# Attention PV with the exponentials stationary: an encoder layer's attention stage on eight cores

## The chip, the cores and the metric

The kernel runs on the 8 NeuronCores of one Trainium2 chip, one batch element on each, without exchange between them. The metric is the device time of one execution in microseconds, that of the slowest core.

## What is computed

The reference is one encoder layer on x of 8 x 4096 x 1024: an adaLN-modulated RMSNorm, one input projection, attention (8 query heads, 2 key-value heads of 64) beside a bidirectional mLSTM (4 heads of 128), one output projection with a gated residual, then a SwiGLU FFN of 2816 with a gated residual and a last RMSNorm. The part that is changed is the attention:

```python
def one_block(q_blk):
    s = jnp.einsum('bkgqd,bksd->bkgqs', q_blk, kt).astype(jnp.float32) * scale
    p = jax.nn.softmax(s, axis=-1).astype(vt.dtype)
    return jnp.einsum('bkgqs,bksd->bkgqd', p, vt)

mix = jnp.concatenate([y_attn, y_mem], axis=-1) @ w_out[l]
```

## The kernel before

Each core goes through three stages, written by hand engine by engine, with semaphores between them. The order on each engine is that of the code.

**Stage 1** projects x, makes q, k and v with their norms and rotations, convolves for the mLSTM, and leaves in SBUF: KT (the keys, head dimension on the partitions, two heads of 64 one above the other), Vaug (V, tokens on the partitions: 32 tiles of 128 tokens x 2 heads x 64), and in DRAM what the mLSTM and attention read later.

**Stage 2** holds attention and mLSTM together. Attention has 32 pairs of query heads and blocks, numbered o (8 blocks of 512 queries, 4 pairs of heads). Each goes over 32 key tiles. One (o, key tile) is a g, 1024 in all; a T is two of them, 512 in all. For each g:

- `scores(g)` (L921, matmul on L931): two matmuls of keys x queries, one for each head of the pair (64 rows each, in the two row halves of the array), to the PSUM banks 0 and 1 or 2 and 3 (g % 2). They wait for exp(g-2), which reads the same banks.
- `exp(g)` on ScalarE (L1092): 128 x 1024 scores to bf16 in `PT[g % 6]`, key tokens on the partitions.
- `weigh(T)` (L947): for both g of T and both heads, V is stationary (64 columns, the heads in the column halves of the array) and 512 columns of PT stream. The outputs add up in bank 4, head dimension on the partitions, queries along the bank.
- `count(T)` (L959): the denominators. A stationary of ones, 32 columns, is put against the same PT, four matmuls in the four column quarters, to bank 6.

TensorE's order is `scores(2T+3)`, `weigh(T)`, `scores(2T+4)`, `count(T)`, and then a fill of the mLSTM, by `fill_at(T)`: in turn "both" (the second step of one item and the first of the next, up to seven matmuls of 128 or 129 columns), "none" and "third" (a table `third`: eight transposes for keys or outputs, or a row or column of the adaLN matrix product). The fills use banks 5 and 7.

At the end of each o (T % 16 == 15) `out_copies(o)` (L1123) on DVE copies bank 4 to Osb and bank 6 to dsb. SP sends four rows of dsb to DRAM and reads them back over the partitions (`gather_den`, L782, at T % 16 == 0), DVE adds and inverts (`reciprocals`, L1111, at T % 16 == 7, in the trace L1113 and L1115), SP writes the result and reads it back broadcast over 64 partitions each (`spread_rec`, L735), GpSimd multiplies it onto Osb (`scale_y`, L851, at T % 16 == 14), and SP stores the result to mix_s (`store_y`, L744). At T = 497 SP waits for the mLSTM's last outputs and loads the first FFN weights and two tiles of x; at T = 498 GpSimd starts to load w_down. From T = 495 on, first_proj puts one matmul of the output projection in each T.

**Stage 3** (`*_stage5`) is the rest of the output projection (`out_proj`, L1398), norm, turn (L1429, L1408) and the FFN over eight blocks of 512 tokens (L1443, L1449, L1419).

## Time and profile before

| | |
|---|---|
| median of 3 runs | 2565.46 us (lowest 2562.02) |
| span of the profiled execution, slowest core (core 3) | 2555.7 us |
| spans of all cores | 2545.0 to 2555.7 us |
| instructions | 45348 |
| TensorE busy | 2406.2 us, 94% |
| ScalarE busy | 1372.5 us, 54% |
| VectorE (DVE) busy | 1046.5 us, 41% |
| GpSimd busy | 483.8 us, 19% |
| from the first exponential's start to the last one's | 490.9 to 1480.8 us |

No time of the profiled execution as a whole is given beside its span; the median of the runs stands 9.8 us above the span. The busy shares are over the whole span, whose stages have different limits. A busy TensorE is not TensorE at its peak: matmuls overlap, and a matmul's own duration (220 to 400 ns) holds a latency that the next one does not wait for. What it costs the next one is seen in the starts. In the rows, PE is TensorE, PEld its weight loads, ACT ScalarE, SPq the queue of SyncE that issues DMAs.

### The profile page before, as it was taken

How to read it: one execution, taken by the hardware profiler on the slowest of the kernel's cores; microseconds unless marked ns; L12 is line 12 of the kernel's file. 1: busy time of each engine (PE TensorE's matmuls, PEld its weight loads, DVE VectorE, ACT ScalarE, POOL GpSimd, SP SyncE). 2: the span in 40 equal slices, each digit the busy share in tenths (PEclk: the TensorE clock that was granted, in tenths of full speed). 3: DMA queues.
4: the chain of work that ended last, by engine and by line, in shares of the span. 5: the costliest groups of instructions: out<-in, count | busy, mean ns of one | idle time of the engine just before them, and what ended most of it. 6: DMA issues, size and time to landing. Idle time of an engine off the chain costs nothing.

```text
span 2555.7 us, 45348 instructions; the slowest of 8 cores (2545.0 to 2555.7 us)
## 1 busy us (share of the span) xinstructions
PE 2406.2 (94%) x14870; PEld 1020.0 (40%) x14870; DVE 1046.5 (41%) x1957; ACT 1372.5 (54%) x1739; POOL 483.8 (19%) x755
## 2 busy tenths in 40 slices
PE   3899999899999999999999989999999999999996
PEld 1444444322333333333333234444444444444442
DVE  1765665211255555555444332424242424151412
ACT  0345544799999999999999931212121212121210
POOL 1332332101133342332322200101010101010100
PEclk8899999999999999999999989999999999999998
DMA  9522231412454553443321365343434353525241
GB/s 170 144 85 81 88 106 42 116 33 60 82 104 84 95 95 87 62 113 80 69 68 43 59 158 144 108 144 116 149 111 153 107 157 104 161 98 167 90 142 42
DMA packets 154515, 262.87 MB, mean 103 GB/s; under 512 B 32496, under 2 KB 68592, under 8 KB 153072
## 3 DMA queue, kind: packets, MB, share of 16 engines
q1 hardware_dynamic: 135296, 205.30, 27.7%
q0 software_dynamic: 18992, 54.67, 11.9%
q8 instruction: 128, 2.10, 0.3%
q14 instruction: 99, 0.81, 0.1%
HBM read 251.21 MB, written 58.11 MB: 121 GB/s over the span
## 4 chain that ended last, share of the span: by engine, by line
PE 63%; ACT 24%; issue 6%; DMA 3%; DVE 2%; ACTq 1%; SPq 0%; POOL 0%; DVEq 0%; POOLq 0%
ACT s_PT L1092 22%; PE psall L1443 12%; PE psall L1449 12%; PE psall L1419 12%; PE psall L368 6%; PE psall L1398 4%; PE psall L931 3%; PE psall L947 3%; PE psall L386 2%; PE psall L399 2%; PE psall L375 2%; PE psall L959 2%; DMA s_xt<-x 1%; DMA s_x<-x 1%; PE psall L404 1%
## 5 line engine op out<-in xcount | busy, mean ns | idle before, releaser
L1092 ACT ACTIVATE s_PT<-psall 128x1024 bf16<-128x1024 f32 x1024 | 959.7, 1047 | 30.2 <-PE psall L931 21.2
L931 PE MATMUL psall<-s_q_t,s_KT 64*128 64x512 bf16 x2048 | 401.4, 383 | 48.9 <-ACT s_PT L1092 31.4
L1495 ACT ACTIVATE s_sg<-psall 128x512 f32<-128x512 f32 x176 | 104.9, 596 | 469.0 <-PE psall L1443 469.0
L1443 PE MATMUL psall<-s_KT,s_wgt 128*128 128x512 bf16 x1408 | 334.3, 380 | 2.6 <-ACT s_KT L1482 2.6
L1449 PE MATMUL psall<-s_KT,s_wut 128*128 128x512 bf16 x1408 | 333.9, 380 | 0.0
L947 PE MATMUL psall<-s_PT,s_Vaug 128*64 128x512 bf16 x2048 | 320.1, 392 | 1.0
L1419 PE MATMUL psall<-s_wdT,s_hid 128*128 128x512 bf16 x1408 | 309.8, 379 | 0.9 <-DVE s_hid L1562 0.9
L1562 DVE TENSOR_TENSOR s_hid<-s_sg,psall 128x512 bf16<-128x512 f32 x176 | 121.0, 687 | 455.5 <-PE psall L1449 455.4
L931 PEld LDWEIGHTS psall<-s_q_t,s_KT 64*128 64x128 bf16 x2048 | 115.2, 92 | 366.3 <-issue 343.8
L959 PE MATMUL psall<-s_PT,s_ones_b 128*32 128x512 bf16 x2048 | 205.2, 390 | 2.6 <-issue 2.6
L1443 PEld LDWEIGHTS psall<-s_KT,s_wgt 128*128 128x128 bf16 x1408 | 138.0, 98 | 169.7 <-issue 4.7
L1449 PEld LDWEIGHTS psall<-s_KT,s_wut 128*128 128x128 bf16 x1408 | 138.1, 98 | 167.4 <-issue 2.2
L1419 PEld LDWEIGHTS psall<-s_wdT,s_hid 128*128 128x128 bf16 x1408 | 137.4, 98 | 165.6 <-issue 1.4
L878 POOL TENSOR_SCALAR s_Cf<-s_Pf,s_EG 128x129 bf16<-128x129 f32 x124 | 89.0, 718 | 495.9 <-DVE s_Pf L1152 439.5
L368 PE MATMUL psall<-s_hT,s_win 128*128 128x512 bf16 x768 | 173.1, 382 | 3.3 <-ACT s_so_st L506 3.3
L1169 DVE COPY s_Hraw<-psall 128x258 f32<-128x258 f32 x128 | 54.6, 426 | 254.1 <-PE psall L1008 235.5
L1349 POOL TENSOR_SCALAR s_ss<-s_ss 128x1 f32<-128x1 f32 x32 | 5.9, 185 | 671.0 <-ACT s_junk L1475 671.0
L947 PEld LDWEIGHTS psall<-s_PT,s_Vaug 128*64 128x64 bf16 x2048 | 72.5, 108 | 117.9 <-issue 117.9
L1398 PE MATMUL psall<-s_wo,s_mb 128*128 128x512 bf16 x496 | 113.5, 383 | 1.9 <-DVE s_Osb L1128 1.9
L1475 ACT ACTIVATE s_junk<-s_x 128x1024 bf16<-128x1024 f32 x32 | 33.8, 1057 | 147.6 <-DVE s_x L1513 147.6
L368 PEld LDWEIGHTS psall<-s_hT,s_win 128*128 128x128 bf16 x768 | 75.2, 99 | 93.8 <-issue 9.8
L959 PEld LDWEIGHTS psall<-s_PT,s_ones_b 128*32 128x32 bf16 x2048 | 52.4, 92 | 119.6 <-issue 119.6
(177 smaller groups left out, 2532.7 us busy)
## 6 DMA issues: line engine op xcount, KB each, us to landing
s_wgt<-wg_s SPq DMA_DIRECT2D x176, 256.0 KB, 2.7
s_wut<-wu_s SPq DMA_DIRECT2D x176, 256.0 KB, 2.7
s_xt<-x SPq DMA_DIRECT2D x62, 512.0 KB, 6.9
s_xt<-w_ada POOLq DMA_DIRECT2D x32, 256.0 KB, 5.4
s_rb<-rec_s SPq DMA_DIRECT2D x64, 128.0 KB
s_QK<-qk_s SPq DMA_DIRECT2D x32, 256.0 KB, 6.4
s_mb<-mix_s SPq DMA_DIRECT2D x8, 1024.0 KB, 5.9
out<-s_Osb POOLq DMA_DIRECT2D x16, 512.0 KB, 3.1
```

The source lines that it names most:

```text
L368: mm = pe.matmul(ps[4 + n % 2][:, :], win[:, k, FMC + f * 128:FMC + (f + 1) * 128], hT[tb % 2][:, k, :], start=(k == 0), stop=(k == 7))
L878: pool.tensor_scalar(Cf[:, (i + 1) % 4, :], Pf[i % 2][:], EG[:, 0, i, j:j + 1], 0.0, op0=ALU.mult, op1=ALU.add).then_inc(pool_cf, 1)
L931: mm = pe.matmul(ps[2 * sl + e][:, :], KT[hp:hp + 64, kt * 128:(kt + 1) * 128], q_t[qb % 2][hp:hp + 64, pr, :], start=True, stop=True)
L947: mm = pe.matmul(ps[4][64 * e:64 * e + 64, :], Vaug[:, kt, e, :], PT[g % 6][:, e * 512:(e + 1) * 512], start=(kt == 0), stop=(kt == 31))
L959: mm = pe.matmul(ps[6][32 * r:32 * r + 32, :], ones_b[:], PT[g % 6][:, e * 512:(e + 1) * 512], start=(T % 16 == 0), stop=(T % 16 == 15))
L1092: act.activation(out=PT[g % 6][:], in_=psall[:, sl * 1024:(sl + 1) * 1024], func=AF.Exp, scale=0.125).then_inc(act_exp, 1)
L1398: mm = pe.matmul(ps[bank][:, :], mb[:, k, ti * 128:(ti + 1) * 128], wo[:, k, hf_ * 512:(hf_ + 1) * 512], start=(k == 0), stop=(k == 7))
L1419: mm = pe.matmul(ps[4 + hf_][:, :], hid[:, j, ti * 128:(ti + 1) * 128], wdT[:, j, hf_ * 512:(hf_ + 1) * 512], start=(j == 0), stop=(j == N ...
L1443: mm = pe.matmul(bg[:, :], wgt[n % 4][:, k * 128:(k + 1) * 128], h2T[:, k, :], start=(k == 0), stop=(k == 7))
L1449: mm = pe.matmul(bu[:, :], wut[n % 4][:, k * 128:(k + 1) * 128], h2T[:, k, :], start=(k == 0), stop=(k == 7))
L1495: act.activation(out=sg[n % 2][:], in_=ps[2 * (j % 2)][:, :], func=AF.Silu).then_inc(act_sg, 1)
L1562: dve.tensor_tensor(out=hid[:, j, :], in0=sg[n % 2][:], in1=ps[2 * (j % 2) + 1][:, :], op=ALU.mult).then_inc(dve_hid, 1)
```

## The change

The matmuls of PV are turned round. The 128 x 128 blocks of PT (128 key tokens x 128 queries) are now the stationary operand, and V with a column of ones, 65 columns, streams: for each g eight matmuls, two heads by four groups of 128 queries. The outputs are token-major (queries on the partitions), 4 x 65 columns in bank 4 for the one head and in bank 6 for the other; the 65th column is the denominator. `count`, the ones stationary, and everything that took the denominators through DRAM are gone, and so is `scale_y` on GpSimd. `weigh` now takes a g and stands twice in each T. DVE copies both banks (`out_copies`, 260 columns each), inverts and multiplies per query at T % 16 == 1 (`normed`), TensorE turns the result in four transposes in a free "third" slot (`turn_o`, placed from four T after the end of the o on), DVE copies it to yst (`turned_o`), and SP stores it two T later. ScalarE's exp(g) waits for PV of g-6 by `pe_PV`. `Vaug` grows from 64 to 65 columns for each head.

```diff
-            Vaug = sb(pm, "Vaug", [128, NT, 2, 64], BF16)
+            Vaug = sb(pm, "Vaug", [128, NT, 2, 65], BF16)
...
+                    pool.memset(Vaug[:, :, :, 64:65], 1.0).then_inc(pool_vone, 1)
...
+                for o in range(31):
+                    T = 16 * (o + 1) + 4
+                    while fill_at(T)[0] != "third" or fill_at(T)[1] in third or (T >= FP and fill_at(T)[1] % 2):
+                        T += 1
+                    third[fill_at(T)[1]] = ("turn_o", o)
+                    store_at[T + 2] = o
...
-                        if T >= 16 and T % 16 == 0:
-                            gather_den(T // 16 - 1)
-                        if T >= 16 and T % 16 == 7:
-                            spread_rec(T // 16 - 1)
-                        if T >= 16 and T % 16 == 15 and T < NS - 1:
-                            store_y(T // 16 - 1)
+                        if T in store_at:
+                            store_y(store_at[T])
...
-                        if T >= 16 and T % 16 == 14 and T < NS - 16:
-                            scale_y(T // 16 - 1)
...
+                def turn_o(o, bank):
+                    pe.wait_ge(dve_ytok, o + 1)
+                    for qs in range(4):
+                        tr = pe.transpose(bank[:, qs * 128:(qs + 1) * 128], ytok[o % 2][:, qs].rearrange("p e d -> p (e d)"), ident[:])
+                    tr.then_inc(pe_oT, 1)
...
-                        if T % 16 == 0 and o >= 1:
-                            pe.wait_ge(dve_osb, o)
-                        for g in (2 * T, 2 * T + 1):
-                            kt = g % 32
-                            for e in range(2):
-                                mm = pe.matmul(ps[4][64 * e:64 * e + 64, :], Vaug[:, kt, e, :], PT[g % 6][:, e * 512:(e + 1) * 512], start=(kt == 0), stop=(kt == 31))
+                        for e in range(2):
+                            if kt == 0 and o:
+                                pe.wait_ge(dve_osb, 2 * o - 1 + e)
...
+                            for qs in range(4):
+                                mm = pe.matmul(ps[4 + 2 * e][:, qs * 65:(qs + 1) * 65], PT[g % 6][:, e * 512 + qs * 128:e * 512 + (qs + 1) * 128],
+                                               Vaug[:, kt, e, :], start=(kt == 0 and qs == 0), stop=(kt == 31), skip_group_check=True)
                         mm.then_inc(pe_PV, 1)
...
                         scores(2 * T + 3)
-                        weigh(T)
+                        weigh(2 * T)
                         scores(2 * T + 4)
-                        count(T)
+                        weigh(2 * T + 1)
...
-                        if T >= 3:
-                            act.wait_ge(pe_den, T - 2)
+                        if g >= 6:
+                            act.wait_ge(pe_PV, g - 5)
...
+                def out_copies(o):
+                    dve.wait_ge(pe_PV, 32 * (o + 1))
+                    if o >= 2:
+                        dve.wait_ge(dve_ytok, o - 1)
+                    for e in range(2):
+                        dve.tensor_copy(Osb2[:, o % 2, e], ps[4 + 2 * e][:, 0:260].rearrange("p (q d) -> p q d", q=4)).then_inc(dve_osb, 1)
+
+                def normed(o):
+                    dve.wait_ge(dve_osb, 2 * o + 2)
+                    dve.reciprocal(rec[o % 2][:], Osb2[:, o % 2, :, :, 64:65]).then_inc(dve_rec, 1)
...
+                def turned_o(o, bank):
+                    dve.wait_ge(pe_oT, o + 1)
+                    if o >= 2:
+                        dve.wait_ge(yst_out[o % 2], 16 * (o // 2))
+                    dve.tensor_copy(yst[o % 2][:], bank[:, 0:512]).then_inc(dve_yst, 1)
...
-                        if T >= 16 and T % 16 == 7:
-                            reciprocals(T // 16 - 1)
+                        if T >= 16 and T % 16 == 1:
+                            normed(T // 16 - 1)
...
-                    store_y(30)
-                    spread_rec(31)
-                    store_y(31)
...
-                    for tt in range(1, 4):
+                    out_proj(1)
+                    turn_o(31, psb[0])
+                    for tt in range(2, 4):
                         out_proj(tt)
```

TensorE before, one T and the next one's beginning in the middle of stage 2 (a row is an instruction, or a run of equal ones; psall is PSUM, s_PT the exponentials, s_q_t the queries, s_ones_b the ones):

```order
L931 MATMUL psall<-s_q_t,s_KT 128x512 x2
L947 MATMUL psall<-s_PT,s_Vaug 64x512 x4
L931 MATMUL psall<-s_q_t,s_KT 128x512 x2
L959 MATMUL psall<-s_PT,s_ones_b 32x512 x4
L1003 MATMUL psall<-s_Vo,s_Sm 128x129
L1005 MATMUL psall<-s_Cf,s_QK 128x129
L1006 MATMUL psall<-s_Vo,s_Sm 128x129
L1008 MATMUL psall<-s_Cb,s_QK 128x129
L981 MATMUL psall<-s_QK 128x128
```

And the same place of the changed kernel:

```order
L909 MATMUL psall<-s_q_t,s_KT 128x512 x2
L928 MATMUL psall<-s_Vaug,s_PT 128x65 x8
L909 MATMUL psall<-s_q_t,s_KT 128x512 x2
L928 MATMUL psall<-s_Vaug,s_PT 128x65 x8
L973 MATMUL psall<-s_Vo,s_Sm 128x129
L975 MATMUL psall<-s_Cf,s_QK 128x129
L976 MATMUL psall<-s_Vo,s_Sm 128x129
L978 MATMUL psall<-s_Cb,s_QK 128x129
L951 MATMUL psall<-s_QK 128x128
```

Four PV matmuls in one place and four counts in the other have become eight PV matmuls in each; scores and fills stand where they stood.

SP before, at the end of stage 2 (the two last outputs of the mLSTM, mix_s<-s_y; then the denominators of o = 30, and from L1322 the first loads for the FFN):

```order
L778 DMA mix_s<-s_y 128x1024
L747 DMA mix_s<-s_yst 128x512
L785 DMA den_s<-s_dsb 1x512 x4
L790 DMA s_den<-den_s 64x2x8 x2
L1322 DMA s_wgt<-wg_s 128x1024
L1325 DMA s_wut<-wu_s 128x1024
```

And the changed kernel there, to the load of x:

```order
L744 DMA mix_s<-s_yst 128x512
L775 DMA mix_s<-s_y 128x1024
L1305 DMA s_wgt<-wg_s 128x1024
L1308 DMA s_wut<-wu_s 128x1024
L1305 DMA s_wgt<-wg_s 128x1024
L1308 DMA s_wut<-wu_s 128x1024
L1305 DMA s_wgt<-wg_s 128x1024
L1308 DMA s_wut<-wu_s 128x1024
L1305 DMA s_wgt<-wg_s 128x1024
L1308 DMA s_wut<-wu_s 128x1024
L1296 DMA s_x<-x 128x1024 x2
```

The six DMAs of the denominators between the mLSTM's last output and the FFN's first weights are gone.

## Rows read from the trace of the kernel before

**Rows 1.** The page, part 1: busy us (share of the span) xinstructions

```profile
PE 2406.2 (94%) x14870; PEld 1020.0 (40%) x14870; DVE 1046.5 (41%) x1957; ACT 1372.5 (54%) x1739; POOL 483.8 (19%) x755
```

**Rows 2.** The exponentials' line: duration ns min/median/max, first and last start us

```profile
L1092 ACT ACTIVATE s_PT<-psall x1024: 1006/1030/1142, 490.9 to 1480.8; 128x1024 bf16<-128x1024 f32 x171
```

**Rows 3.** Windows, exponentials alone: us, ACT busy (x), clock, DMA share, GB/s

```profile
900.00:1000.00 100.00, 94.76 (x102) 1.00 0.47 84
...
1300.00:1400.00 100.00, 99.51 (x107) 1.00 0.19 52
```

**Rows 4.** Chain of waits near 1450 us: start us, us, what

```profile
1447.07 0.34 PE psall L931 x2
...
1447.55 0.77 ACT s_PT L1092
...
1448.47 0.69 ACT s_PT L1092
...
1451.18 1.06 ACT s_PT L1092
...
1452.38 0.37 PE psall L931
```

**Rows 5.** Timeline of TensorE: start us, us, engine, line, operation, out<-in, count

```profile
903.00 0.62 PE L1026 MATMUL psall<-s_ident,s_Kb 128*128 128x128 bf16 x8
...
926.11 1.89 PE L121 MATMUL psall<-s_xt,s_cond 128*1 128x512 bf16 x8
927.94 0.39 PE L931 MATMUL psall<-s_q_t,s_KT 64*128 64x512 bf16 x2
...
928.81 0.39 PE L931 MATMUL psall<-s_q_t,s_KT 64*128 64x512 bf16 x2
929.13 0.40 PE L959 MATMUL psall<-s_PT,s_ones_b 128*32 128x512 bf16 x4
929.46 0.23 PE L1003 MATMUL psall<-s_Vo,s_Sm 128*128 128x129 bf16 x1
...
929.97 0.39 PE L931 MATMUL psall<-s_q_t,s_KT 64*128 64x512 bf16 x2
...
933.24 1.05 PE L127 MATMUL psall<-s_ones_f,s_mrow 1*128 1x1 f32 x8
```

**Rows 6.** Timeline of weight loads, windows 902.990:902.998 and 903.005:903.02

```profile
903.00 0.10 PEld L1026 LDWEIGHTS psall<-s_ident,s_Kb 128*128 128x128 bf16 x1 [0.23 <-issue]
...
903.00 0.11 PEld L1026 LDWEIGHTS psall<-s_ident,s_Kb 128*128 128x128 bf16 x2 [0.23 <-issue]
```

**Rows 7.** Groups of DVE by form, 486 to 1486: busy us, mean ns | idle before

```profile
L1169 DVE COPY s_Hraw<-psall 128x258 f32<-128x258 f32 x128 | 54.6, 426 | 254.1 <-PE psall L1008 235.5 <-PE psall L1006 18.6
...
L1128 DVE COPY s_Osb<-psall 128x512 f32<-128x512 f32 x32 | 22.1, 689 | 28.2 <-PE psall L947 28.1
```

**Rows 8.** Chain of waits, 1430 to 1512 us

```profile
1456.51 6.12 DMA den_s<-s_dsb
...
1468.72 29.47 DMA s_x<-x
```

**Rows 9.** Timeline of TensorE at the start of stage 3

```profile
1484.81 12.21 PE L1398 MATMUL psall<-s_wo,s_mb 128*128 128x512 bf16 x48 [1.87 <-DVE s_Osb L1128]
...
1510.65 1.87 PE L1443 MATMUL psall<-s_KT,s_wgt 128*128 128x512 bf16 x4 [2.60 <-ACT s_KT L1482]
```

**Rows 10.** Windows: us, PE, PEld, DVE, ACT, POOL busy (x), clock, DMA share, GB/s

```profile
1096.00:1100.00 4.00, 4.00 (x27) 1.15 (x25) 2.59 (x6) 2.41 (x3) 2.09 (x3) 0.59 0.08 13
```

**Rows 11.** Timeline of TensorE in that window

```profile
1097.79 0.61 PE L931 MATMUL psall<-s_q_t,s_KT 64*128 64x512 bf16 x2
1098.32 0.62 PE L959 MATMUL psall<-s_PT,s_ones_b 128*32 128x512 bf16 x4
```

More of the change, by code:

```diff
@@ L619, in build @@
                 xt5 = sb(p2, "xt5", [128, 2048], F32)
-                Osb2 = sb(p2, "Osb", [128, 1024], F32)
-                dsb2 = sb(p2, "dsb", [128, 1024], F32)
-                rb2 = sb(p2, "rb", [128, 1024], F32)
-                den = [sb(p2, "den%d" % i, [128, 2, 8], F32) for i in range(2)]
+                Osb2 = sb(p2, "Osb", [128, 2, 2, 4, 65], F32)
+                x2b = sb(p2, "x2b", [128, 1024], F32)
+                rec = [sb(p2, "rec%d" % i, [128, 2, 4, 1], F32) for i in range(2)]
+                ytok = [sb(p2, "ytok%d" % i, [128, 4, 2, 64], BF16) for i in range(2)]
                 yst = [sb(p2, "yst%d" % i, [128, 512], BF16) for i in range(2)]
                 wa2 = xt5.bitcast(BF16)[:, :].rearrange("p (k n) -> p k n", k=8)
-                Osb, dsb, rb = ([t[:, i * 512:(i + 1) * 512] for i in range(2)] for t in (Osb2, dsb2, rb2))
+                Oflat = Osb2[:].rearrange("p o e q d -> p (o e q d)")
                 pA = p2.enter_context(ExitStack())
@@ L682, in build @@
                     third[8 * (n - 1) + 1] = ("ada_col", n)
-                kt_order = [v for k, v in sorted(third.items()) if v[0] in ("kt_b", "kt_f")]
-                kt_place = {v: m for m, v in enumerate(kt_order)}
                 def fill_at(T):
@@ L692, in fill_at @@
                     return "third", NI + t - 3 * NI - 1
+                store_at = {}
+                for o in range(31):
[4 more added lines that the diff above has]
+                    store_at[T + 2] = o
+                kt_order = [v for k, v in sorted(third.items()) if v[0] in ("kt_b", "kt_f")]
+                kt_place = {v: m for m, v in enumerate(kt_order)}
                 def fin_item(T):
@@ L778, in store_y4 @@
                         sp.dma_start(out=mix_s[512 + j * 128:512 + (j + 1) * 128, q * 1024:(q + 1) * 1024], in_=y4[og % 2][:]).then_inc(y4_out[og % 2], 16)
-                    def gather_den(o):
-                        sp.wait_ge(dve_dsb, o + 1)
-                        for r in range(4):
-                            sp.dma_start(out=den_s[o % 2, r:r + 1, :], in_=dsb[o % 2][32 * r:32 * r + 1, :]).then_inc(den_w, 16)
-                        sp.wait_ge(den_w, 64 * (o + 1))
-                        if o >= 2:
-                            sp.wait_ge(rec_w, 16 * (o - 1))
-                        for e in range(2):
-                            sp.dma_start(out=den[o % 2][64 * e:64 * e + 64], in_=den_s[o % 2, 2 * e:2 * e + 2].rearrange("r (p j) -> p r j", j=8)).then_inc(den_r, 16)
                     for i in range(4):
@@ L848, in sp_stage2 @@
                             store_y4((I - 15) // 8 - 4)
-                    gather_den(31)
-                def scale_y(o):
-                    pool.wait_ge(rec_r, 32 * (o + 1))
-                    if o >= 2:
-                        pool.wait_ge(yst_out[o % 2], 16 * (o // 2))
-                    pool.tensor_tensor(out=yst[o % 2][:], in0=Osb[o % 2][:], in1=rb[o % 2][:], op=ALU.mult).then_inc(pool_yst, 1)
                 def pool_stage2():
@@ L951, in count @@
-                    def count(T):
-                        if T == 0:
-                            pe.wait_ge(act_gate, 5)
-                            pe.wait_ge(dve_gate, 2)
-                        if T % 16 == 0 and T:
-                            pe.wait_ge(dve_dsb, T // 16)
-                        for r in range(4):
-                            e, g = r // 2, 2 * T + r % 2
-                            mm = pe.matmul(ps[6][32 * r:32 * r + 32, :], ones_b[:], PT[g % 6][:, e * 512:(e + 1) * 512], start=(T % 16 == 0), stop=(T % 16 == 15))
-                        mm.then_inc(pe_den, 1)
+                        if g >= 2 * NS - 2:
+                            pe.wait_ge(act_exp, g + 1)
@@ L1340, in sp_stage5 @@
                             load_w(n)
+                            if n == 8:
+                                store_y(31)
                         if tb + 1 < NB:
```

83 lines of the change are left out of this document (35 added, 48 removed).

## Prediction

> **What bounds the kernel now.** I read the page's busy table first, then the exponentials by themselves, then one item of work on TensorE, then the seam between attention and FFN. TensorE is busy 94% of the span and ScalarE 54% [rows 1], but those are averages over three stages. In the attention stage 1024 exponentials start between 490.9 and 1480.8 us [rows 2], and with its tail the stage takes 991 us. ScalarE is all but full there: 94.76 of the 100 us from 900 on, 99.51 from 1300 on, and the same engine gets through 102 exponentials in the first window and 107 in the second [rows 3]. So at 1300 it sets the pace alone, and at 900 something else holds it now and then.
>
> The pace when nothing holds it is in the chain of waits, where exponentials follow each other: they start at 1447.55, 1448.47 and, three later, 1451.18, which is 0.92 and then 0.90 us apart [rows 4]. I take 0.91: 1024 x 0.91 = 932 us is ScalarE's floor. The stage is 59 us above it, and only this excess is for sale.
>
> Who holds it? Scores g go into the PSUM pair that exp g-2 reads. From the start of an exp to the scores that wait for it is 1452.38 - 1451.18 = 1.20 us; from scores to their exp 1447.55 - 1447.07 = 0.48, a little more with both matmuls [rows 4]: together 1.70. Two exponentials give 1.81, so TensorE may be 0.10 us late, no more. What counts is the distance from one pair of scores to the next, which I call a step; it should stay under 0.91 + 0.10. A step with PV is 928.81 - 927.94 = 0.87 [rows 5]. A step with the counts and the seven mLSTM matmuls is 929.97 - 928.81 = 1.16; the one with the adaLN row is 1.83 for that alone. After a step of 0.87 no reserve is left, so each 1.16 costs ScalarE about 0.20. There are some 85 such steps, 23 with six matmuls, 46 with eight transposes (about 0.25 each), 8 adaLN rows (1.4 each) and 8 adaLN columns (0.65 each): 17 + 3 + 12 + 11 + 5 = 48, and about 10 us of single stops and the start.
>
> **What the change removes and adds on TensorE.** Out go 2 PV and 2 count matmuls for each exp, in come 8 of 65 columns, each with its own 128-column weights. The price p of one is the crux, and no row shows it.
> - Low end: a stream of 512 columns takes 929.46 - 929.13 = 0.33 us with the change of shape behind it; 0.10 of that is the change (below), so 0.22 to 0.23 is the stream, and 65/512 of it 28 ns.
> - High end: eight transposes, 128 columns on 128-column weights, take 0.62 us, of which one alone is 0.23 [rows 5]: (0.62 - 0.23)/7 = 56 ns. As those stream twice the columns, 56 is a bound if the weight load is hidden at all; if it were as long as a 128-column stream and not hidden, p would be 56 + 27 = 83.
> - Which? The second weight load of such a run: one load in the window up to 902.998, two by 903.02 with the span of both only 0.01 longer [rows 6]. So the second load started some 10 to 15 ns after the first, when the array's spare set of weights was free again. A load of that length hides under a stream of 27 ns. I take p = 30 ns.
>
> The return from 128x128 to the scores' 64x128 shape costs 0.10: the fill at 929.46 takes 0.51 for seven matmuls at 0.056 = 0.39 [rows 5]. Scores to PV is 0.32 as scores to counts is now (929.13 - 928.81). So a step becomes 0.32 + 8 x 0.030 + 0.10 = 0.66, against 0.87 and 0.65. The fills are 128x128 already, so the change of shape between counts and fill goes: with seven matmuls 0.66 + 0.39 = 1.05, with eight transposes 0.66 + 0.45 = 1.11. As every step before them is now 0.66, each starts with the full reserve of 0.10, and costs 1.05 - 1.01 = 0.04 or 0.10. The adaLN fills keep their price: what is saved at the counts (0.33 against 0.24) is spent on entering another shape, so 8 x 1.45 and 8 x 0.65.
>
> **What it costs elsewhere.** DVE loses two copies of 0.69 and two small operations for each head pair, and gets two copies of 260 columns (0.43 each, as the 258-column one; both kinds in [rows 7]), a reciprocal (0.2), the scaling (about 0.7, like a 512-column operation) and the copy after the turn (0.7): +0.7 us x 32 = 22 us more in an engine that idles more than half of the stage. GpSimd loses 32 scalings. Four transposes for each pair of heads make a step of 0.88, free. All DMAs of the denominators go; they were off the path except at the seam.
>
> The new exposure is the edge between head pairs. The last PV's result is ready about 0.2 us after its stream; DVE needs 0.43 + 0.35 for the two copies; Counted from the scores before the last PV: PV ends its stream at 0.56, the copies are done at about 1.2 and 1.6; TensorE's next scores start at 0.91 and end at 1.23, so it stops at the second bank for some 0.3, and the scores after that start at about 1.8, where ScalarE wants them (2 x 0.91). Behind that waiting matmul stand the next scores, and ScalarE behind them. When DVE still has a 1.2 us operation in hand, the delay shows: about 6 of 31 edges x 0.6 = 4 us. Both ends: 0 to 25 (0.8 at all 31).
>
> **Sum for the stage.** 932 + 85 x 0.04 + 46 x 0.10 + 12 + 5 + 4 (edges) + 4 (start and single stops) = 964, that is -27.
>
> **The seam.** TensorE's first FFN matmul comes at 1510.65, out_proj ran from 1484.81 [rows 9]. The chain goes through the load of x that is issued at 1468.72 and lands 29.47 us later, and ahead of it through a wait of 6.12 us for the denominators' write [rows 8]. Both the wait and the small reads queued before the weights go, so x comes some 8 us earlier. Late next is out_proj itself: 1484.81 + 12.21 = 1497.0 [rows 9]. Behind the landing at 1498.2 come 12.4 us today; of them some 2 belong to the tile whose load was late and drop out, which leaves 1497.0 + 10.4 = 1507.4. So -3 (0 to -6). The four transposes of the last pair (0.3) are inside. FFN and projections do not change.
>
> -27 - 3 = -30. The profiled span of 2555.7 becomes 2526. The median of the runs is 2565.5, 9.8 above the span, which I take as what lies around it: **2535.5 us**.
>
> **Rivals.**
> 1. The load is only partly hidden, p = 45 to 56. For it: the only 128-column runs in the trace are at 56 and nothing shows them faster. Against: the pair of loads of rows 6. At 56 a step is 0.87 and fills are 1.26 and 1.32; 85 x 0.27 + 23 x 0.2 + 46 x 0.32 + 20 = 63, stage 1004 with the rest, and 2575. At 45 the same way 2556.
> 2. The slower side: the load is not hidden, p = 83. TensorE becomes the bound everywhere: a step is 0.32 + 0.66 + 0.10 = 1.08, x 1024 = 1106, plus fills of about 100 (1390 short matmuls at 0.056, the adaLN fills): 1207, +216, so 2778. It decides from p = 0.063, where the stage reaches 1044. For it: a long unbroken stream of such pairs is nowhere in the trace. The Trainium skill, "TensorE: Matmul & The Clock Gate", section "Back-to-back issue gap", says just this, that sustained pairs of load and matmul with 128 columns run about 81 ns apart; by it the sum would be near this rival's. Against it the trace has 56 in runs of eight.
> 3. The granted clock falls. TensorE will idle more in each step. After one of today's single stops it was 0.59 in the 4 us from 1096 [rows 10], that is 1.2 GHz for most of it, and scores to counts took 0.53 instead of 0.32 [rows 11]. A step would be 0.53 + 8 x 0.054 + 0.1 = 1.07, fills double: about +300, 2860, if it held for the stage. Against: each idle is now only 0.2 to 0.3 us.
> 4. DVE is late at most edges: +21, 2556. For it: DVE's operations of 1.2 us stand in line before the copies. Against: it idles between items.
> 5. The faster side: edges and fills cost nothing and the pace is 0.904 throughout: 926 + 17 + 4 = 947, with -6 at the seam 2515 or a little less.
>
> **How the numbers follow.** Forecast 0.64 (its own range 2520 to 2550). Rivals 1 and 4 together 0.19, rival 2 0.08, rival 3 0.03, rival 5 0.06. The range for 8 in 10 reaches down to rival 5 and up past rival 1: 2510 to 2578. Two per cent is about what a measurement of this kernel can tell from no change, here 2514 and 2617: faster 0.05 (the outer part of rival 5), slower 0.11 (rivals 2 and 3), within 0.84.
>
> **What would show it.** Eight PV matmuls in a row spanning about 0.43 us with the tail (0.2 + 7 x 0.030): right; 0.6 or more: rival 1; 0.8: rival 2. Exponentials at 105 or more in each 100 us between 700 and 1000; the attention stage 955 to 975 long; waits of ScalarE for scores mostly at the adaLN fills; PV waiting for the Osb copies under 1 us at an edge; the load of x landing before out_proj ends; clock at 1.00 through the stage. The forecast is wrong if the PV steps are over 0.91, or if the stage shrinks and the FFN start does not move with it.

## The result and the profile after

| | before | after |
|---|---|---|
| median of 20 executions each, us | 2564.47 | 2573.15 |
| range, us | 2559.22 to 2921.74 | 2560.03 to 2832.74 |
| ratio after to before, 95% interval | | 1.0032 (1.0016 to 1.0048) |
| the profiled execution, us | 2565.46 | 2577.08 |
| its span (slowest core), us | 2555.7 | 2575.5 |

Forecast were 2535.5 us and a range of 2510 to 2578. The measured median lies in the range, on the wrong side of the kernel before: a small loss where a gain of 30 us was forecast. In some executions one die or one pair of cores runs at a lower clock for a while; ratios leave the die-wide ones out, and where the others move a median, I compare the length of the attention stage in the trace instead.

The page of the kernel after: the span, part 1, one queue of part 3 and two groups of part 5 (busy us, mean ns of one, idle before and its releaser).

```profile
span 2575.5 us, 53353 instructions; the slowest of 8 cores (2541.3 to 2575.5 us)
...
PE 2334.7 (91%) x19094; PEld 1207.3 (47%) x19094; DVE 1052.4 (41%) x1988; ACT 1370.7 (53%) x1739; POOL 446.8 (17%) x724
...
q8 instruction: 161, 2.64, 0.4%
...
L1066 ACT ACTIVATE s_PT<-psall 128x1024 bf16<-128x1024 f32 x1024 | 957.2, 1052 | 57.5 <-PE psall L909 47.9
```

TensorE is busy 72 us less than in [rows 1], as meant, with 4224 more matmuls. The spans of the cores, 2541 to 2576, lie 34 us apart.

What of the steps was foreseen can be read on core 7, which was little disturbed (timeline of TensorE: start us, us, line, out<-in, count; L909 are the scores, L928 is PV, L1002 the transposes of K):

```profile
902.31 0.39 PE L909 MATMUL psall<-s_q_t,s_KT 64*128 64x512 bf16 x2 [0.22 <-ACT s_PT L1066]
902.63 0.42 PE L928 MATMUL psall<-s_Vaug,s_PT 128*128 128x65 bf16 x8
903.22 0.39 PE L909 MATMUL psall<-s_q_t,s_KT 64*128 64x512 bf16 x2 [0.17 <-ACT s_PT L1066]
903.54 0.42 PE L928 MATMUL psall<-s_Vaug,s_PT 128*128 128x65 bf16 x8
903.80 0.61 PE L1002 MATMUL psall<-s_ident,s_QK 128*128 128x128 bf16 x8
904.34 0.39 PE L909 MATMUL psall<-s_q_t,s_KT 64*128 64x512 bf16 x2
```

Eight PV matmuls span 0.42 us, so p is (0.42 - 0.20)/7 = 31 ns against the 30 taken. The plain step idles 0.17 to 0.22 us for ScalarE at its end, and the step with eight transposes is 904.34 - 903.22 = 1.12 against 1.11. TensorE isn't ScalarE's bound in a plain step any more. Yet ScalarE gets through fewer exponentials (windows of core 3: us, PE, PEld, DVE, ACT, POOL busy (x), clock, DMA share, GB/s):

```profile
800.00:900.00 100.00, 86.93 (x1134) 52.19 (x1133) 50.72 (x121) 88.75 (x95) 32.13 (x50) 0.95 0.50 83
900.00:1000.00 100.00, 86.90 (x1164) 52.53 (x1164) 52.12 (x125) 90.19 (x97) 31.80 (x50) 0.97 0.48 77
...
1100.00:1200.00 100.00, 81.40 (x1084) 48.62 (x1084) 48.00 (x116) 86.57 (x92) 26.02 (x41) 0.90 0.41 89
...
1300.00:1400.00 100.00, 87.49 (x1232) 52.40 (x1230) 48.79 (x115) 99.44 (x108) 23.30 (x28) 1.00 0.15 35
```

The count behind ACT is that of the exponentials: 97 from 900 on where [rows 3] have 102, and 92 from 1100 on, at a clock of 0.90. From 1300 on, where few transfers run (DMA share 0.15), ScalarE is full. What TensorE itself waits for in the stage, core 3, 490 to 1508 us (line waited at, releaser, us in total, times, longest us):

```profile
PE psall L909 <- ACT s_PT L1066: 105.4, 511, 4.3
PE psall L928 <- issue: 17.8, 7, 5.6
PE psall L909 <- issue: 4.4, 1, 4.4
PE psall L928 <- DVE s_Osb L1090: 2.6, 14, 0.2
```

The first row is the wished-for idling, in 511 small pieces. The edges between head pairs, which I feared, cost 0.2 us at 14 places. But eight times, 22 us in all, TensorE stopped with nothing to wait for: "issue". One of these places, again core 3:

```profile
861.22 0.39 PE L909 MATMUL psall<-s_q_t,s_KT 64*128 64x512 bf16 x2
861.54 0.33 PE L928 MATMUL psall<-s_Vaug,s_PT 128*128 128x65 bf16 x5
865.03 0.27 PE L928 MATMUL psall<-s_Vaug,s_PT 128*128 128x65 bf16 x3 [3.16 <-issue]
...
866.49 0.62 PE L928 MATMUL psall<-s_Vaug,s_PT 128*128 128x65 bf16 x8
```

The stop, 3.16 us before 865.03, falls in the middle of a group of eight matmuls that wait for no semaphore between them. It looks as if TensorE had run out of instructions. (The last line, a group behind it, has 0.62 us in place of 0.42; below.) TensorE's instruction queue is in the table of DMA queues (q8: packets, MB, share; a second instruction queue, q14, has smaller packets and hardly changed). Nothing of it starts from 858 to 861.9; from 861.9 to 865 there is this:

```profile
q8 instruction: 1, 0.02, 1.9%
```

It is a packet of 2.64 MB/161 = 16.4 KB; it starts at 862.5, the one before had started at 844.2. Each took 0.92 us: the packet came late, it was not slow. The 4224 added matmuls with their 4224 weight loads are 8448 instructions, and the queue has 161 - 128 = 33 packets more than before (128 on its page): 8448/33 = 256 instructions in each. The Trainium skill ("Perfetto Trace Analysis", section "The 4-stage abstract model") says that an instruction has 64 bytes; 256 of them are 16.4 KB, and the trace agrees.

After the stop the granted clock is down for some 3 us (windows of core 3, columns as above):

```profile
865.50:868.50 3.00, 3.00 (x32) 1.79 (x31) 0.01 (x1) 1.97 (x2) 0.00 (x0) 0.54 0.87 171
869.50:872.50 3.00, 2.64 (x41) 1.62 (x39) 2.45 (x8) 2.96 (x4) 0.73 (x2) 1.00 0.00 0
```

To add this up over all cores I took, from each core's trace, the 1023 distances between starts of neighbouring exponentials, subtracted 0.912 us from each, and summed the rest by what TensorE did in between; a distance over 1 us too long (0.6 where no adaLN fill explains it) counts as a stop, with what ScalarE loses in the lower clock right behind it. Mean over the eight cores, us:

```
                      stage   seven/six  transposes  adaLN  steps without  stops (range
                      length  matmuls                       a fill         over cores)
before                988.5   22.3       10.2        16.4   0.1             4.4 (2 to 6)
after                1000.0   11.7        6.3        17.6   5.1            24.0 (12 to 40)
after, other chip     998.5   11.7        6.3        17.6   4.8            22.7 (9 to 38)
```

The fills gave back 14.5 us. The stops took 19.6 and the steps without a fill 5.0, and since the kernel ends with its slowest core, the scatter between cores counts too.

A stop of this table is any long distance between exponentials, and not every one is a late instruction. Sorted by what ended the wait, the mean core of the kernel after has (in brackets the kernel before):

- 9.1 us (0.8) of TensorE's issue waits, like the one above;
- 8.3 us (0.9) in which ScalarE idles although the scores that it waits for are recorded as run: their signal came late;
- 2.6 us (2.0) of one wait for DVE near the end of the stage, on every core of both kernels;
- 3.6 us (0.7) of steps in the lower clock behind a stop, and 0.3 us (0.1) of waits for a load.

The second kind on core 1 (TensorE, then ScalarE), and the third on core 3:

```profile
1071.45 0.39 PE L909 MATMUL psall<-s_q_t,s_KT 64*128 64x512 bf16 x2 [0.17 <-ACT s_PT L1066]
...
1072.52 0.39 PE L909 MATMUL psall<-s_q_t,s_KT 64*128 64x512 bf16 x2
...
1073.28 0.39 PE L909 MATMUL psall<-s_q_t,s_KT 64*128 64x512 bf16 x2
1073.61 0.42 PE L928 MATMUL psall<-s_Vaug,s_PT 128*128 128x65 bf16 x8
1078.14 0.61 PE L909 MATMUL psall<-s_q_t,s_KT 64*128 64x512 bf16 x2 [4.12 <-ACT s_PT L1066]
```

```profile
1076.97 2.96 ACT L1066 ACTIVATE s_PT<-psall 128x1024 bf16<-128x1024 f32 x3 [3.84 <-remote]
```

```profile
1472.17 0.61 PE L1007 MATMUL psall<-s_ident,s_hn 128*128 128x128 bf16 x8 [1.98 <-DVE s_hn L1218]
```

TensorE had instructions here: it ran both pairs of scores and then waited for ScalarE, whose exponential starts 4 us late. All waits of this kind but one of 0.8 us begin between 1067 and 1096 us, and the cores issue their 4-byte stores (experiment 2) between 1061.7 and 1081.5 us.

The seam became shorter as forecast. Line by line on core 3 (instructions: duration ns min/median/max, first and last start us), out_proj and the first FFN matmuls:

```profile
L1376 PE MATMUL psall<-s_wo,s_mb x48: 376/379/634, 1510.2 to 1522.2; 128*128 128x512 bf16 x48
...
L1424 PE MATMUL psall<-s_KT,s_wgt x31: 379/379/634, 1531.9 to 1545.0; 128*128 128x512 bf16 x31
```

The FFN starts 9.3 us behind out_proj's end (1522.6), where it was 13.6 in [rows 9]. From the last exponential's end to the first FFN weight load it is 28.0 us before and 23.2 after, mean of the cores.

### The profile page after: what moved, and what is told of

It is laid out like the page before. It is cut to its first block, busy times and chain, and to the rows that moved or that the text cites. A ratio compares the mean times of both kernels' runs of the same rounds, so it can differ in the third digit from the quotient of the medians.

```text
span 2575.5 us, 53353 instructions; the slowest of 8 cores (2541.3 to 2575.5 us)
## 1 busy us (share of the span) xinstructions
PE 2334.7 (91%) x19094; PEld 1207.3 (47%) x19094; DVE 1052.4 (41%) x1988; ACT 1370.7 (53%) x1739; POOL 446.8 (17%) x724
## 3 DMA queue, kind: packets, MB, share of 16 engines
q0 software_dynamic: 18992, 54.67, 11.7%
q8 instruction: 161, 2.64, 0.4%
## 4 chain that ended last, share of the span: by engine, by line
PE 65%; ACT 22%; issue 7%; DVE 3%; DMA 1%; ACTq 0%; POOL 0%; another core or an unknown queue 0%; SPq 0%; DVEq 0%; POOLq 0%
ACT s_PT L1066 20%; PE psall L1424 12%; PE psall L1397 12%; PE psall L1430 12%; PE psall L367 5%; PE psall L928 5%; PE psall L909 5%; PE psall L1376 4%; PE psall L385 2%; PE psall L398 2%; PE psall L374 2%; DMA s_xt<-x 1%; PE psall L403 1%; PE psall L118 1%; PE psall L339 1%
## 5 line engine op out<-in xcount | busy, mean ns | idle before, releaser
L909 PE MATMUL psall<-s_q_t,s_KT 64*128 64x512 bf16 x2048 | 407.5, 387 | 119.0 <-ACT s_PT L1066 105.4
L928 PE MATMUL psall<-s_Vaug,s_PT 128*128 128x65 bf16 x8192 | 440.3, 196 | 23.8 <-issue 17.8
L928 PEld LDWEIGHTS psall<-s_Vaug,s_PT 128*128 128x128 bf16 x8192 | 312.9, 98 | 266.2 <-issue 261.5
L909 PEld LDWEIGHTS psall<-s_q_t,s_KT 64*128 64x128 bf16 x2048 | 119.3, 93 | 219.2 <-issue 182.8
L385 PE MATMUL psall<-s_raw,s_Dg 128*128 128x512 bf16 x320 | 74.8, 378 | 5.2 <-DVE s_v_st L553 4.0
L858 POOL TENSOR_SCALAR s_Cb<-s_Pb,s_EG 128x129 bf16<-128x129 f32 x124 | 47.7, 385 | 174.6 <-DVE s_Pb L1143 149.7
```

The lines of the kernel that those rows point to most:

```text
L385: mm = pe.matmul(ps[6 + m % 2][:, :], Dg[:, f, k5, :], raw[b % 2][:, f, k5:k5 + 512], start=(k5 == 0), stop=(k5 == 4))
L909: mm = pe.matmul(ps[2 * sl + e][:, :], KT[hp:hp + 64, kt * 128:(kt + 1) * 128], q_t[qb % 2][hp:hp + 64, pr, :], start=True, stop=True)
L928: mm = pe.matmul(ps[4 + 2 * e][:, qs * 65:(qs + 1) * 65], PT[g % 6][:, e * 512 + qs * 128:e * 512 + (qs + 1) * 128], Vaug[:, kt, e, :], st ...
```

## The experiments

Theory A: TensorE must fetch more often. In the window from 1300 it runs 1232 matmuls in 100 us (784 before), each with a weight load, so 256 instructions last 256/24.6 = 10.4 us (16.3 before), and it comes to a stop when other transfers hold its instruction queue up. Rival B: the stops come from the exponentials as weights or from the turned outputs. Rival C: not stops but the wait of the seven-matmul fills for DVE's K operations ate the gain. In the result lines below, "stops" and "stage" are the means of the table above, worked out in the same way from one profiled execution of each kernel, and "issue" is the part of the stops that TensorE's issue waits make up, which alone is what theory A speaks of. 1.8 to 3.1 us of the stops are the wait for DVE in every kernel.

**1. More instructions without the change** (before_halves): the kernel before with its 512-column matmuls halved.

```diff
-mm = pe.matmul(ps[4][64*e:64*e+64, :], Vaug[:, kt, e, :], PT[g % 6][:, e*512:(e+1)*512], ...)
+for hq in range(2):
+    mm = pe.matmul(ps[4][64*e:64*e+64, hq*256:(hq+1)*256], Vaug[:, kt, e, :],
+                   PT[g % 6][:, e*512+hq*256:e*512+(hq+1)*256], ...)
```

> The kernel before, with each 512-column PV and denominator matmul issued as two of 256 columns: the same products and the same columns on the array, 4096 more pairs of weight load and matmul, so TensorE has about as many instructions in stage 2 as in the kernel after, but the exponentials still stream. Theory A (TensorE runs out of fetched instructions when other transfers hold up the instruction queue, and more instructions mean more such stops): TensorE stops of 1 to 6 us appear all through stage 2, some 15 to 30 us a core instead of about 4, and the time rises to 2575 to 2600. Rival B (the stops belong to the stationary exponentials or the turned outputs): stops stay near 4 us, as before, and the time stays within 2560 to 2570, plus at most 160 x 0.05 = 8 us where the fills get longer by the added starts.

Measured: 2569.62 against 2560.68 for the kernel before on that chip, ratio 1.0033 (1.0020 to 1.0046); stage 1001.0, stops 15.0 (9 to 20), fills as before. The same products, the same layout, and a loss as large as the change's, though made otherwise: nothing is won at the fills, and the stops rise by 10.6 us (issue 0.8 to 6.0, late signals 0.9 to 3.8), not by 19.6. The waits of TensorE on core 5, 490 to 1466, put it where theory A wants it: at the short halved matmuls (L962 are counts).

```profile
PE psall L962 <- issue: 7.2, 3, 4.3
PE psall L1007 <- issue: 1.6, 1, 1.6
```

The queue has 160 instruction packets, 32 more than before, for 2 x 4096 more instructions: again 256 each. The time is a little under the 2575 that I set as the lower end; rival B as the only cause, with stops near 4 us, is out. With 8192 added instructions against 8448 the halved matmuls bring about half of the added stops; whether the other half belongs to the new form of PV wasn't tested.

**2. The 4-byte stores** (after_rows). At T = 300 the kernel writes the adaLN gates to DRAM as single elements.

```diff
-sp.dma_start(out=gv_s[i].rearrange("(k p) -> p k", p=128), in_=modT[:, ...], allow_slow_non_contiguous=True)
+sp.dma_start(out=gv_s[n // 6:n // 6 + 1, n % 2 * 512:(n % 2 + 1) * 512], in_=mrow[0:1, :])
```

> The kernel after, with the two stores of the adaLN gates as 4-byte elements (some 2000 packets at 1080 to 1092 us) replaced by four stores of contiguous 2 KB rows, their bias added on DVE; all is still computed. Theory A: the stops of 1080 to 1099 us go (5 to 12 us on the slow cores), those elsewhere stay; the time falls by 4 to 10 us to 2563 to 2569. Rival B: a stop stays at about 1085 to 1100 and the time stays at 2573.

Measured: ratio to before 1.0010 (0.9983 to 1.0037), where the kernel after has 1.0032; stage 990.6, stops 15.8 (5 to 27), issue 9.8. No core has a stop from 1040 to 1130 any more. The 8.2 us that went are the late signals (8.3 to none); TensorE's issue waits stayed (9.1 and 9.8). The median of the 13 executions is 2573.66; the ratio times the 2560.68 of the kernel before gives 2563.

**3. Fewer transfers** (after_no_loads), and its control with the kernel before.

```diff
-if kind == "third" and ... == "ada_row" and I // 8 + 2 < 12:    # adaLN weight loads
+if kind == "third" and ... == "ada_row" and I // 8 + 2 < 5:
-if T % 8 == 5 and 4 <= T // 8 < 48:                             # casts of FFN weights
+if T % 8 == 5 and 4 <= T // 8 < 6:
```

> The kernel after with the row stores of after_rows and, besides, 28 of the 32 adaLN weight loads of stage 2 and 42 of the 44 FFN weight casts left out (the later adaLN rows and the FFN use the blocks that are loaded, so modulation and FFN results are those of other weights); TensorE's instructions are the same. Theory A: nearly all stops in stage 2 go (under 5 us a core instead of 24 mean), its length falls by 15 to 22 us to about 978 to 985, the clock stays at 1.00 nearly throughout, and the time falls to 2545 to 2558. Rival B (the stops come from TensorE's own instruction stream): they stay at 15 or more us a core and the time falls by no more than the 5 to 10 us of the row stores.

> The kernel before with the same 28 adaLN weight loads and 42 FFN weight casts left out as in after_no_loads (later adaLN rows and the FFN use other weights), as its control. Theory A: TensorE has fewer instructions, so there is little to win: its stops in stage 2 fall from 4.4 us a core by 1 to 3, and the FFN behind by the 5 us that after_no_loads showed; the time is 2550 to 2556, and after_no_loads is 6 to 12 us below it, so that without the loads the change gains what its shorter fills and seam give. Rival (the loads cost every order of work alike): it falls by as much as the kernel after did, to about 2530 to 2540, and after_no_loads isn't faster than it.

after_no_loads has the row stores of experiment 2 besides, before_no_loads and halves_no_loads (experiment 4) keep the 4-byte stores.

Measured: after_no_loads 2544.36 against 2560.68, ratio 0.9941 (0.9928 to 0.9953); stage 980.8, stops 6.5 (4 to 11), issue 1.5. before_no_loads, ratio 0.9976 (0.9930 to 1.0021) on another chip; stage 988.6, stops 4.9, no issue wait among them: nothing won in the stage, and 5.2 us in the FFN (from its first weight load to the end 1039.3, before 1044.5), as in after_no_loads (1039.1). So the same transfers cost the kernel after 10 us of stage (990.6 of after_rows to 980.8) and the kernel before none. On core 3 of after_no_loads the issue waits are down to two:

```profile
PE psall L946 <- issue: 1.2, 1, 1.2
...
PE psall L993 <- issue: 0.7, 1, 0.7
```

**4. Both at once** (halves_no_loads): the halved matmuls without the loads.

> before_halves (4096 more matmuls, exponentials streaming) with the adaLN loads and casts left out as in before_no_loads. Theory A: it is more instructions together with other transfers that stop TensorE, so stops fall from 15.0 us a core to 5 to 8, the stage from 1001 to 989 to 993, and the time is within 3 us of before_no_loads' (some 6 below the kernel before). Rival (more instructions stop TensorE by themselves): stops stay at 12 or more.

Measured: 2562.63 against 2562.28, ratio 0.9983 (0.9951 to 1.0014); stage 995.2, stops 9.7 (5 to 17). They fall from 15.0, less than I expected. The issue part falls from 6.0 to 2.3; what stays is mostly something else, 3.5 us of late signals at the 4-byte stores and 1.8 us of the wait for DVE. So TensorE's issue waits take both, many instructions and other transfers.

**5. Which transfers** (after_no_casts, after_no_ada): after_rows without the casts alone, and without the adaLN loads alone.

> after_rows with 42 of the 44 FFN weight casts left out, the adaLN loads kept (the FFN uses one block of weights). Theory A with the casts as the main burst: stops fall from 16 us a core to under 10, time 2548 to 2556. If the adaLN loads are the main burst instead, stops stay at 12 to 16 and the time falls only by the FFN's 5 us, to 2556 to 2568.

> after_rows with 28 of the 32 adaLN weight loads left out, the casts kept (the later adaLN rows use one block of weights). If the adaLN loads are the main burst: stops under 10 us a core, time 2552 to 2560. If the casts are: stops 12 to 16 us, time 2560 to 2572. If it takes both together with the loads of K, V and Q: both this run and after_no_casts fall to about 10.

Measured: stops 8.7 and 9.1, issue 3.1 and 3.5 (9.8 in after_rows), stage 982.9 and 983.5; medians 2645.05 and 2594.62 on a chip where the kernel before had 2584.31, ratios 0.9962 (0.9918 to 1.0007) and 0.9944 (0.9887 to 1.0000). The medians can't answer the expected times; the stops can. Neither kind is the cause by itself: either one gone takes away nearly as much as both, which speaks for their coming together.

**6. Rival C** (after_order): the order of the fills.

```diff
-return ("both", "none", "third")[t % 3], t // 3
+return ("both", "third", "none")[t % 3], t // 3
```

> The kernel after with the order of the fills changed from both, none, third to both, third, none, so that DVE's 1.2 us Ktb and Ktf operations have a stretch without a fill behind them before the next seven-matmul fill. Theory A leaves the fills' wait on DVE as a second, smaller loss: the seven-matmul step after a turned K goes from 1.17 to about 1.07, worth 30 x 0.10 = 3 us; the stops stay at about 24 us; the time is 2568 to 2572. Rival C (the fills that wait on DVE are what ate the gain): the stage falls by 10 us or more and the time to 2563 or below.

Measured: 2570.80, ratio 1.0026 (1.0004 to 1.0048); stops 21.6 (11 to 40), issue 11.9. The transposes cost 3.8 instead of 6.3, the fills of seven and fewer matmuls 11.1 instead of 11.7, the adaLN rows 0.5 less: 3.6 us. The mechanism is there and small. In the kernel after, a fill behind turned K or q waits in front of L951 (core 7 of after, timelines of TensorE and then of DVE):

```profile
905.05 0.39 PE L909 MATMUL psall<-s_q_t,s_KT 64*128 64x512 bf16 x2
905.38 0.42 PE L928 MATMUL psall<-s_Vaug,s_PT 128*128 128x65 bf16 x8
905.63 0.22 PE L973 MATMUL psall<-s_Vo,s_Sm 128*128 128x129 bf16 x1
...
905.81 0.22 PE L978 MATMUL psall<-s_Cb,s_QK 128*128 128x129 bf16 x1
905.96 0.22 PE L951 MATMUL psall<-s_QK 128*128 128x128 bf16 x1
...
906.23 0.39 PE L909 MATMUL psall<-s_q_t,s_KT 64*128 64x512 bf16 x2
```

```profile
904.59 1.23 DVE L1170 TENSOR_TENSOR s_Ktf<-psall,s_Aa 128x1024 bf16<-128x1024 bf16 x1 [1.30 <-PE psall L1002]
```

DVE's operation ends at 905.82, L951 starts at 905.96, 0.15 behind its forerunner instead of 0.06, and the step is 906.23 - 905.05 = 1.18. Rival C, which wanted 10 us, is out.

**7. The same bytes at other times** (after_spread, after_timed, after_timed_order, and a control). after_spread moves the five loads of a group to five places of SyncE's program. SyncE, though, runs ahead until a semaphore holds it, so after_timed adds a wait on the scores' counter; it also moves K and V away from the adaLN loads, so that the two edits' shares can't be told apart. All four have the row stores of experiment 2.

```diff
-if kind == "both" and I % 8 == 4: load_bw(G); load_out(G - 4)
+SPREAD = (20, 23, 25, 27, 34)
+for k in range(18):
+    if T - 24 * k in SPREAD:
+        sp.wait_ge(pe_S, 2 * T)
+        ...                       # one of the five loads
```

> after_rows with SyncE's loads of stage 2 spread out: the five loads of a group of eight items (K, V, q, k, V of the outputs) at five different fills instead of one, the three broadcasts at T 330, 338 and 346, the x loads at 350 and 354; the same bytes and all computed. Theory A (bursts of transfers hold up the instruction queue): stops fall from 16 to 6 to 12 us a core, above all those every 48 to 52 us (759, 806, 859, 911, 962), and the time to 2553 to 2565. Rival (the fetch is late whatever else runs, or because of the GpSimd queue's transfers alone): stops stay at 14 to 18 and the time stays within 2560 to 2575.

> after_spread with each of the spread loads held until TensorE has computed the scores of its place (in after_spread SyncE issued them as soon as buffers were free, q and k at one time still), and K and V moved to other places than the adaLN loads. Theory A: stops fall below after_spread's 9.2 us a core to 4 to 8, stage 2 is 978 to 983 us long, and the time is 6 to 14 us under the kernel before of the same chip. Rival (what is left are stops whatever else runs): stops stay at 9 to 10 and the time at that of after_spread.

> after_timed with the fill order of after_order (both, third, none), which there took 3.4 us off the fills (transposes 6.3 to 3.8, adaLN rows 12.0 to 11.5, seven-matmul fills 11.7 to 11.1): stage 2 another 2 to 4 us shorter than after_timed's, at 975 to 980, and the time 8 to 17 us under the kernel before of the same chip. If the other order puts adaLN loads and casts together again, stops rise by more than that and the two are equal.

> The kernel before with the same three edits (row stores of the gates, held and spread loads, fill order): the control that tells the edits' worth from the change's. Theory A: its TensorE had 4.4 us of stops, so it gains 2 to 4 us of stops and 0 to 4 us of fill order: 2 to 8 us under the kernel before, and after_timed_order stays 6 to 12 us below it. Rival: it gains as much as the kernel after did from them, 15 to 20 us, and the change is worth nothing or less even without stops.

Measured, mean over the cores:

```
                     median us  before, same  ratio (95%)              stage  stops          issue
                                chip, us
after_spread         2572.43    2584.31       0.9953 (0.9917-0.9988)   983.3   9.2 (4 to 14)  4.4
after_timed          2554.04    2562.28       0.9961 (0.9926-0.9995)   979.4   5.5 (3 to 8)   1.1
after_timed_order    2560.22    2562.28       0.9978 (0.9953-1.0004)   973.3   3.5 (3 to 7)   0.0
before_timed_order   2554.72    2562.28       0.9973 (0.9963-0.9984)   985.8   2.2 (2 to 4)   0.0
```

TensorE's issue waits go step by step as the bursts do, from 9.8 in after_rows to 4.4, 1.1 and none, with all bytes moved and all instructions issued. Of the 3.5 us of stops that are left, 2.9 are the wait for DVE. On core 3 of after_timed_order, 490 to 1466, TensorE has no issue wait any more, and ScalarE's on core 1 are nearly all at the adaLN fills:

```profile
ACT s_PT L1100 <- PE psall L943: 18.5, 18, 2.5
```

Two expectations failed here. The stage of after_timed_order is 12.5 us shorter than its control's, but the median of its executions is 5.5 above it. The two of its 11 executions without the event below took 2534.81 and 2534.87, the control's seven like ones 2552.56 to 2554.99. In the other nine one pair of cores ended 26 us late.

**8. The late pair** (timed_order_2, after_2, before_timed_2, on another chip). These windows of after_timed_order are of core 2, then core 1 (columns as above):

```profile
1520.00:1600.00 80.00, 80.00 (x307) 33.14 (x305) 18.04 (x25) 10.66 (x18) 1.46 (x4) 0.81 0.37 103
```

```profile
1520.00:1600.00 80.00, 80.00 (x372) 36.22 (x371) 27.57 (x35) 13.51 (x23) 4.28 (x11) 1.00 0.43 133
```

Cores 2 and 3 had a granted clock of 0.81 from 1493.5 to 1654.1, at the start of the FFN.

> after_timed_order once more, beside the kernel after itself and its control. In 9 of its 11 executions one pair of cores ended 26 us behind the others, with a granted clock of 0.812 for 160 us at the start of the FFN, which 2 of 29 of the kernel before had on that chip. If that belongs to this kernel, it comes again in most executions and the median is near 2560; if it belongs to the chip and the hour, it comes as often in after_2 and in the kernel before, and undisturbed executions take 2533 to 2537. In both cases the length of stage 2 is 972 to 976 us.

> The kernel after, unchanged, on the chip of timed_order_2: stops of TensorE in stage 2 15 to 30 us a core on average, the cores' spans scattered by 30 us in one execution, the time 2560 to 2585. If the pair with the 0.812 clock belongs to the new PV form, it shows up here too in most executions.

> before_timed_order once more on the same chip: 2552 to 2556, stops near 2 us a core; the ratio of timed_order_2's undisturbed executions to its is 0.991 to 0.994, what the change is worth once its stops are gone.

Measured: timed_order_2 2562.01 (ratio 0.9964, 0.9913 to 1.0015), stage 973.1, stops 3.3, and a late pair in all 7 executions that its ratio counts; in the profiled one it is again cores 2 and 3, at 0.81 from 1493.0 to 1655.2. after_2: 2585.00 (ratio 1.0032, 0.9987 to 1.0077), stage 998.5, stops 22.7. before_timed_2: 2566.11 (ratio 0.9961, 0.9919 to 1.0004), stage 986.1, stops 2.7, a late pair in 6 of 12. Of the executions of the kernel before that the ratios count, 10 of 21 had one there, and 2 of 22 on the chip of experiment 7. In the profiles of after_2 and before_timed_2 the stretch lies at 114 to 276 us, in the first stage; only after_timed, after_timed_order and timed_order_2 show it at the FFN. But after_timed_order's profile has both: cores 4 and 5 were at 0.81 from 112 to 279 us and ended as late (2557.3 and 2558.7 us) as cores 2 and 3 (2557.6). A late pair in 9 of 11 and 7 of 7 executions of one program, on two chips, speaks for a part of this program in it; in which stage it struck is known of the profiled ones alone, and the stretch in the first stage comes with every kernel. Why, stays open: a pause ahead of the FFN, or cores that reach it at different times, weren't tried. With no execution of timed_order_2 without it, the ratio that I wanted from this run can't be had.

## Why the prediction was wrong, point by point

Right in mechanism and size: p (31 ns against 30), the steps with transposes (1.12 against 1.11), the adaLN fills (17.6 against 17), the seam (mean -4.8, forecast -3, range 0 to -6). Of the signs named, two stayed out: 105 or more exponentials in each 100 us between 700 and 1000 (95 and 97 in the windows of core 3) and a clock of 1.00 through the stage (0.95 and 0.97 there).

**The step that failed is the term "4 (start and single stops)".** It was taken over from the kernel before. It measured 25: 1.1 at the start and 24.0 of stops, 9.1 in TensorE's issue waits, 8.3 in late signals at the 4-byte stores, 3.6 in the lower clock behind both, 2.6 in a wait for DVE and 0.3 for a load. I had even read such a stop: [rows 10] showed the clock behind it. I took it for a fixed price of the place and did not ask what it was: an issue wait there too, of 1.0 to 2.6 us on three cores of the kernel before. What the term holds grows with the instructions that TensorE needs per us, which the change raises from 15.7 to 24.6: the issue waits and the late signals grew in the halved kernel too. I had counted neither those instructions nor what the instruction queue shares the DMA engines with. Why a signal comes late at those stores is open.

**The steps without a fill** were put at nothing beyond the floor and cost 5.1 (0.1 before). Some 2 us of it is the lower clock behind stops; the other 3 are still there between the two timed kernels, which have no issue waits, and their cause isn't known.

**"85 x 0.04 + 46 x 0.10" was too small.** The fills cost 11.7 + 6.3 = 18.0 and not 8.0. Part is DVE's wait behind turned K (3.6 us with the adaLN rows, experiment 6). The rest is a size: the step with seven matmuls is 1.07 and not 1.05 (from 1071.45 to 1072.52 on core 1) and costs about 0.09 and not 0.04, and the 40 fills of five or six matmuls, put at nothing, cost about 3 us. The reserve of 0.10 was read from four rows, too few for a difference of 0.04.

**"4 (edges)"** measured nothing: 0.2 us, 14 times.

**Sum for the stage.** Forecast 964 (its terms add up to 965), measured 1000.0: start and stops +21, steps without a fill +5, fills +10, adaLN +0.6, edges -4, and +2 for the pace (0.912) and the last exponential's own length; together +35. Against the kernel before (988.5) the mean core lost 11.5 in the stage and won 4.8 at the seam; the span of the slowest grew by 19.8, as stops are 12 us on one core and 40 on another.

**The rivals.** 1 (p = 45 to 56) and 2 (p = 83) fell with the first timeline. The rule of the Trainium skill behind rival 2 ("TensorE: Matmul & The Clock Gate", section "Back-to-back issue gap") gives 81 ns for 128 columns; the rows show 31 ns for 65 columns in groups of eight, with 128-column weights. 3 (the clock falls for the stage) was right only for some us behind a stop. 4 (DVE at the edges) fell. None of them had the queue of instructions or a late signal.

**What the change is worth without its stops.** Between the two timed kernels the stage is 12.5 us shorter (17.2 in the fills, less 1.3 for stops, nearly all of it the wait for DVE (2.9 against 1.8), 2.9 in steps without a fill, and the rest at the adaLN fills) and the seam 5.7: 18 us in place of the 30 forecast. Executions without a late pair differ by 2554.6 - 2534.8 = 20. after_spread (0.9953) and after_timed (0.9961) are below the kernel before with intervals that exclude 1, where the kernel after has 1.0032, and so is the control (0.9973). after_timed_order has the shortest stage and mostly loses it again to the late pair.

## What to carry to other kernels

Count what an engine issues per us, not only what it is busy for: four 512-column matmuls replaced by eight short ones can free the array and leave TensorE without instructions. An idle time of 1 to 6 us that ends in "issue" in the middle of a group without waits was a late instruction packet here; look for the packet inside it or up to 2 us ahead of it, and for transfers that were issued together some us before. Spread those in time with a wait of their own, since an engine that only issues DMAs runs ahead of the place where its line stands. Sort stops by what ends them before giving them one cause: here a third were late signals at 4-byte stores, and gone with those.

## What the runs showed of the hardware

- TensorE's instructions come in packets of 256 (16.4 KB). In the stop of 861.9 to 865.0 the packet before had started 18 us earlier; at 10.4 us for 256 instructions that is nearly two packets' worth. That the engine holds two packets is argued from this one distance, not shown.
- Stores of single 4-byte elements (2 x 1024 on each core) go with waits of ScalarE of up to 5 us for scores that are recorded as run: 8.3 us a core in the kernel after, none with rows of 2 KB in their place. What holds the signal isn't shown.
- The largest stops often come in pairs of cores: 2 and 3 both 40 us in the kernel after, 6 and 7 with 40 and 37 in after_order, 4 and 5 with 30 and 38 in after_2; but 0 and 1 had 22 and 12 in the kernel after. That a neighbour's traffic counts beside the core's own is a guess from this, and not tested.
- A weight load of 128 columns hides under a matmul of 65: 31 ns a pair at the clock of 1.00, and 0.62 us instead of 0.42 for eight behind a stop.
- A granted clock of 0.81, between the two levels, for 160 us on both cores of a pair at one time; a pair that had it ended some 26 us later than the others.
